# Loads, attention scratch, mixing and S5 norm rearranged ahead of a mixture of experts

## The diff under test

- The four early slabs of `ada_w` are asked for at once; the fourth goes to a buffer of its own. `s5_cmat_re` and `s5_b_re` are loaded once and copied on POOL. The rope angles are worked out earlier on DVE, and the q projection comes before the transposition of the S5 input operands on PE.
- In attention the scale and sign go into the q norm weight; the second map's exponentials stay in PSUM; each map has its own semaphore step for the maximum; the transposed probabilities have one bank in place of two; the normed output has a tile per token tile.
- The attention half of the mixing is done for all four tiles among the S5 output's steps, and times gate 1 plus x it waits in SBUF; the S5 half is added later, multiplied there by the S5 norm's factor of its token.
- The softmax of the gates moves behind the expert loop. The work on the expert biases is cut into pieces of 512 columns and waits for its loads alone.
- In the expert loop the products that look up rows (`rows(b + 3)`) come after the second transposition of the activations.

```diff
                 sp.dma_start(x_all[64 * k:64 * k + 64], x_v[k]).then_inc(s["x_loaded"], 16)

             def early_slab(n):
-                sp.dma_start(ring[:, n % RING].rearrange("p k n -> p (k n)").rearrange("p (k n) -> p k n", k=2),
-                             slab_src(n)).then_inc(ring_sem[n % RING], 16)
+                dst = ring[:, n].rearrange("p k n -> p (k n)").rearrange("p (k n) -> p k n", k=2) if n < RING else slab[0][:]
+                sp.dma_start(dst, slab_src(n)).then_inc(ring_sem[n] if n < RING else s["slab_loaded"], 16)

             def w_in_chunk(slot, col):
                 sp.dma_start(ring[:, slot], win_v[:, :, col * 512:(col + 1) * 512]).then_inc(ring_sem[slot], 16)
-            for n in range(RING):
+            for n in range(4):
                 early_slab(n)
-            sp.dma_start(adabc[:], I["ada_b"][0][0:2 * D].rearrange("(k p) -> p k", p=P)).then_inc(s["ada_b_loaded"], 16)
-            sp.dma_start(n1c[:], I["norm1_w"][0].rearrange("(k p) -> p k", p=P)).then_inc(s["ada_b_loaded"], 16)
-            sp.wait_ge(s["ada_mm"], 1)
-            early_slab(3)
             sp.wait_ge(s["ada_mm"], 2)
             w_in_chunk(U_SLOT, 3)
             sp.wait_ge(s["ada_mm"], 3)
             w_in_chunk(Q_SLOT, 0)
-            sp.wait_ge(s["ada_mm"], 4)
             w_in_chunk(K_SLOT, 1)
...
+            sp.wait_ge(s["scan_done"], 1)
+            sp.wait_ge(s["ada_row"], 3)
+            sp.wait_ge(s["mod_stored"], 32)
+            for t in range(NT):
+                for k in range(2):
+                    sp.dma_start(xr[64 * k:64 * k + 64, t, :], xv[2 * t + k]).then_inc(s["xr_loaded"], 16)
+            sp.wait_ge(s["pv_mm"], NT * HEADS)
+            for q in range(3):
+                sp.dma_start(bsrc[32 * q:32 * q + 32, 0:2048], I["mlp1_b"][0]).then_inc(s["bias_src"], 16)
+                sp.dma_start(bsrc[32 * q:32 * q + 32, 2048:3072], I["mlp2_b"][0]).then_inc(s["bias_src"], 16)
             sp.wait_ge(s["o_ev"], NT)
-            sp.wait_ge(s["mod_stored"], 32)
             sp.dma_start(mod[:].rearrange("p a d -> p (a d)"), dram["mod_rows"][0].partition_broadcast(P)).then_inc(s["mod_loaded"], 16)
...
             pool.dma_start(glub[:], I["s5_glu_b"][0].rearrange("(t p) -> p t", p=P)).then_inc(s["param_loaded"], 16)
             pool.dma_start(outw[:], I["s5_out_norm_w"][0].rearrange("(t p) -> p t", p=P)).then_inc(s["param_loaded"], 16)

+            pool.wait_ge(s["s5_nat"], 64)
+            pool.tensor_copy(CC[:, :, 2, :], CC[:, :, 0, :]).then_inc(s["nat_dup"], 1)
+            pool.tensor_copy(BB[:, 2, :], BB[:, 0, :]).then_inc(s["nat_dup"], 1)
             pool.wait_ge(s["ada_b_loaded"], 32)
             pool.wait_ge(s["ada_col"], 1)
...
                                pattern=[[1, P]], channel_multiplier=-1).then_inc(s["consts2"], 1)

             pool.wait_ge(s["bias_src"], 96)
-            pool.wait_ge(s["s5_done"], 4)
-            ch(pool.tensor_copy(bcat[:], bsrc[:]))
-            for q in (1, 2):
-                ch(pool.tensor_tensor(bsrc[32 * q:32 * q + 32], bsrc[32 * q:32 * q + 32],
-                                           bcat[32 * q:32 * q + 32], ALU.subtract))
+
+            parts = [slice(512 * p, 512 * p + 512) for p in range(6)]
+            for cc_ in parts:
+                ch.free(pool.tensor_copy(bcat[:, cc_], bsrc[:, cc_]))
             ch.sync()
...
             ch = Chain(act, s["act"])

             act.dma_start(ccol[:, 0, :], I["c"][0].rearrange("(t p) -> p t", p=P)).then_inc(s["c_loaded"], 16)
-            for k, n in enumerate(("s5_cmat_re", "s5_cmat_im", "s5_cmat_re")):
+            for k, n in enumerate(("s5_cmat_re", "s5_cmat_im")):
                 act.dma_start(CC[:, :, k, :], I[n][0].rearrange("d g c p -> (d g c) p")
-                              .rearrange("(t q) p -> q t p", q=P)).then_inc(s["s5_nat"], 16)
-            for k, n in enumerate(("s5_b_re", "s5_b_im", "s5_b_re")):
+                              .rearrange("(q t) p -> q t p", t=8)).then_inc(s["s5_nat"], 16)
+            for k, n in enumerate(("s5_b_re", "s5_b_im")):
                 act.dma_start(BB[:, k, :], I[n][0].rearrange("d g p c -> (d g) (p c)")).then_inc(s["s5_nat"], 16)
+            act.dma_start(adabc[:], I["ada_b"][0][0:2 * D].rearrange("(k p) -> p k", p=P)).then_inc(s["ada_b_loaded"], 16)
+            act.dma_start(n1c[:], I["norm1_w"][0].rearrange("(k p) -> p k", p=P)).then_inc(s["ada_b_loaded"], 16)
...
             def o_out(t):
                 act.wait_ge(s["o_tr"], t + 1)
-                if t == 0:
+                if t == 2:
                     act.wait_ge(s["kp_half"], 32 * STEPS)
-                act.activation(catT[:, 0:4, t * P:(t + 1) * P], bank[7][:].rearrange("p (k n) -> p k n", n=P),
+                act.activation(cat_a[t][:].rearrange("p k n -> p (k n)"), bank[7][:],
                                ACT.Identity).then_inc(s["o_ev"], 1)

             def probs_out(m):
                 act.wait_ge(s["a_tr"], m + 1)
                 if m >= 2:
                     act.wait_ge(s["pv_mm"], m - 1)
-                act.activation(aT[:, m % 2].rearrange("p k q -> p (k q)"), bank[4 + m % 2][:],
+                act.activation(aT[:, m % 2].rearrange("p k q -> p (k q)"), bank[4][:],
                                ACT.Identity).then_inc(s["a_ev"], 1)
             for n in range(NT * HEADS):
                 t, h = n // HEADS, n % HEADS
-                act.wait_ge(s["sc_max"], n + 1)
                 if n >= 2:
                     act.wait_ge(s["a_tr"], n - 1)
                 for c in range(2):
-                    act.activation(ee[:, n % 2, c, :], bank[2 * (n % 2) + c][:], ACT.Exp, scale=scale,
-                                   bias=att_s[:, n % 2, 2 + c:3 + c],
+                    act.wait_ge(s["sc_max"], 2 * n + c + 1)
+                    act.activation(score_bank(n, 1)[:] if c else ee[:, n % 2, :], score_bank(n, c)[:], ACT.Exp, scale=-1.0,
+                                   bias=att_s[:, n % 2, c:c + 1],
                                    accum_out=att_s[:, n % 2, 4 + c:5 + c]).then_inc(s["sc_exp"], 1)
                 if n >= 2:
...
             for n in (0, 2, 1, 3):
                 act.wait_ge(s["y_tr"], 1 + (0, 2, 1, 3).index(n))
                 act.activation(yT[:, n, :], bank[n][:], ACT.Identity).then_inc(s["y_ev"], 1)
+            def s_square(n):
+                act.wait_ge(s["s_act"], n + 1)
+                act.activation(sqT[:, n, :], sT[:, n, :], ACT.Square).then_inc(s["s_sq"], 1)
             for n in range(4):
                 act.wait_ge(s["g_mm"], n + 1)
                 if n == 0:
                     act.wait_ge(s["param_loaded"], 16 * 19)
-                act.activation(sT[:, n, :], bank[n][:], ACT.Sigmoid, bias=glub[:, n:n + 1]).then_inc(s["g_sig"], 1)
+                act.activation(bank[n][:], bank[n][:], ACT.Sigmoid, bias=glub[:, n:n + 1]).then_inc(s["g_sig"], 1)
+                if n:
+                    s_square(n - 1)
+            s_square(3)
             for n in range(4):
-                act.wait_ge(s["s_act"], n + 1)
-                act.activation(sqT[:, n, :], sT[:, n, :], ACT.Square).then_inc(s["s_sq"], 1)
+                act.activation(cat_s[:, n, :], sT[:, n, :], ACT.Identity, scale=outw[:, n:n + 1]).then_inc(s["s5_done"], 1)
             act.wait_ge(s["g_mm"], 5)
-            act.activation(gluw[:, 0, :], bank[0][:], ACT.Sqrt, scale=1.0 / 512, bias=sgn[:, 2:3]).then_inc(s["s_sq"], 1)
...
                 act.wait_ge(s["x1_ready"], t + 1)
-                act.dma_start(dram["x1_rows"][t * P:(t + 1) * P, :], x1[:, t % 2, :]).then_inc(s[f"x1_stored{t % 2}"], 16)
-                if t + 2 < NT:
...
-                act.activation(gat[:, t, :], mx8[:, 0:TOPK], ACT.Exp, bias=gs[:, 2:3], accum_out=gs[:, 0:1]).then_inc(s["g_exp"], 1)
...
                 ch(tt(O, O, bc(qk_s[:, 2, 0:8], 2, DV, [P, HEADS, DV]), ALU.mult))
                 ch(tt(O, O, bc(subw[:], 1, HEADS, [P, HEADS, DV]), ALU.mult))
                 dve.nop().then_inc(s["o_n"], 1)
-            ch(dve.tensor_scalar(subw[:], subw[:], 1.0 - LAMBDA_INIT, None, ALU.mult))
             dve.wait_ge(s["q_ev"], 8)
             for n in range(NT * HEADS + 1):
                 if n < NT * HEADS:
                     dve.wait_ge(s["sc_mm"], 2 * (n + 1))
                     for c in range(2):
-                        ch.free(dve.tensor_reduce(att_s[:, n % 2, c:c + 1], bank[2 * (n % 2) + c][:], AX.X, ALU.max))
-                    ch.sync()
-                    dve.tensor_scalar(att_s[:, n % 2, 2:4], att_s[:, n % 2, 0:2], -(QK ** -0.5), None,
-                                      ALU.mult).then_inc(s["sc_max"], 1)
+                        dve.tensor_reduce(att_s[:, n % 2, c:c + 1], score_bank(n, c)[:], AX.X, ALU.min).then_inc(s["sc_max"], 1)
                 if n >= 1:
                     m = n - 1
                     dve.wait_ge(s["sc_exp"], 2 * n)
                     rm = rr[:, (m // HEADS) % 2, m % HEADS, :]
                     ch(dve.reciprocal(rm, att_s[:, m % 2, 4:6]))
```

(180 more changed lines are left out.)

156 lines of the change are left out of this document (78 added, 78 removed).

## What the kernel has to compute

```python
c_act = silu(c)
mod = c_act @ ada_w + ada_b                      # 6 rows of 1024
sh1, sc1, g1, sh2, sc2, g2 = split(mod, 6)
h = rms_norm(x, norm1_w) * (1 + sc1) + sh1       # x: (512, 1024)
q, k, v, u = split(h @ w_in, 4)                  # 512 columns each
lam = exp(sum(lambda_q1 * lambda_k1)) - exp(sum(lambda_q2 * lambda_k2)) + lambda_init
# attention: 8 heads, two maps per head, head width 32, values 64 wide
q, k = rope(rms_norm(q, q_norm_w)), rope(rms_norm(k, k_norm_w))
p = softmax(q @ k.T * 32**-0.5)                  # for each of the two maps
a_out = rms_norm((p[0] - lam * p[1]) @ v, subln_w) * (1 - lambda_init)
# S5: bidirectional diagonal state-space model on u, 32 groups of 16 channels
for di in (0, 1):
    abar, bbar = discretise(s5_lambda[di], s5_log_step[di], s5_b[di])
    xs = scan(abar, u @ bbar, reverse=(di == 1))
    y += real(xs @ s5_cmat[di])
y = gelu(y + u * s5_d)
y = y * sigmoid(y @ s5_glu_w + s5_glu_b)
s_out = rms_norm(y, s5_out_norm_w)               # over 512 channels of a token
x = x + g1 * (concat[a_out, s_out] @ w_out)
# mixture of 32 experts, the 4 best of a token
h2 = rms_norm(x, norm2_w) * (1 + sc2) + sh2
logits = h2 @ router_w + router_b
top_vals, top_idx = top_k(logits, 4); gates = softmax(top_vals)
x = x + g2 * sum_over_4(gate * expert(h2))       # expert: h2 @ mlp1_w[e], clamped SwiGLU, @ mlp2_w[e]
```

## The kernel as it stood

| what | value |
|---|---|
| time, median of 3 (lowest to highest) | 1865.34 us (1863.36 to 1872.93) |
| time of the profiled execution | 1869.19 us |
| span in its profile | 1867.5 us |
| PE busy | 1505.7 us (81%) |
| DVE busy | 847.5 us (45%) |
| POOL busy | 527.4 us (28%) |
| ACT busy | 308.3 us (17%) |
| HBM traffic | 263 GB/s over the span |
| chain that ended last, share of the span | PE 50%, DMA 20%, SP queue 14%, DVE 11% |

### Profiler output for the unedited kernel

The page is one execution under the profiler, slowest core; times in us unless marked ns, Lnnn a source line. Parts: engine busy times, 40 slices in busy tenths (PEclk is TensorE's granted clock), DMA queues, the critical chain, the costliest instruction groups (busy, mean ns, idle before and its releaser), DMA issues.

```text
span 1867.5 us, 48585 instructions
## 1 busy us (share of the span) xinstructions
PE 1505.7 (81%) x19875; PEld 839.8 (45%) x19875; DVE 847.5 (45%) x1910; ACT 308.3 (17%) x838; POOL 527.4 (28%) x493
## 2 busy tenths in 40 slices
PE   0789989688755799999989899898788878976770
PEld 0446545246333455555545455455344434532330
DVE  2598396454455644444334343344233333331235
ACT  2232234144112111111111111111001101100000
POOL 2053998300240222232222222222112212211120
PEclk9899955578877899999999999899899989987785
DMA  9431320447346370437696998989999999999987
GB/s 218 180 45 30 127 58 1 115 178 228 120 158 226 114 290 20 160 153 307 266 391 266 409 367 349 409 349 408 408 408 408 408 409 408 408 409 408 409 320 272
DMA packets 145379, 495.59 MB, mean 265 GB/s; under 512 B 24072, under 2 KB 28308, under 8 KB 141216
## 3 DMA queue, kind: packets, MB, share of 16 engines
q1 hardware_dynamic: 130992, 468.04, 66.2%
q0 software_dynamic: 8416, 19.33, 3.0%
q10 hardware_dynamic: 5872, 6.82, 1.2%
HBM read 474.19 MB, written 17.84 MB: 263 GB/s over the span
## 4 chain that ended last, share of the span: by engine, by line
PE 50%; DMA 20%; SPq 14%; DVE 11%; ACT 2%; issue 2%; ACTq 1%; DVEq 0%; POOLq 0%
PE bank L1657 28%; DMA w_ring<-mlp_w 17%; SPq L401 13%; PE bank L1397 4%; PE bank L1551 2%; DMA b_nat<-s_b_re 2%; PE bank L1473 2%; PE bank L1482 1%; PE bank L1338 1%; PE bank L1676 1%; PE bank L1649 1%; DVE att_small L1079 1%; DVE in_ops L875 1%; DVE probs L1089 1%; PE bank L1637 1%
## 5 line engine op out<-in xcount | busy, mean ns | idle before, releaser
L1657 PE MATMUL bank<-w_ring,xs_T 128*32 128x256 f32 x10240 | 618.1, 394 | 60.6 <-DMA w_ring<-mlp_w 60.6
L1657 PEld LDWEIGHTS bank<-w_ring,xs_T 128*32 128x32 f32 x10240 | 333.7, 113 | 307.2 <-DMA w_ring<-mlp_w 94.3
L598 POOL DMA_INDIRECT xs<-h_rows,row_idx x82 | 189.5, 2311 | 763.6 <-DVE row_idx L1244 745.8
L1657 PE MATMUL bank<-w_ring,act_T 128*32 128x256 f32 x5120 | 336.2, 402 | 83.3 <-DMA w_ring<-mlp_w 59.8
L1262 DVE TENSOR_SCALAR glu<-bank 128x128 f32<-128x128 f32 x160 | 46.7, 292 | 546.1 <-PE bank L1657 546.1
L1657 PEld LDWEIGHTS bank<-w_ring,act_T 128*32 128x32 f32 x5120 | 154.9, 114 | 207.6 <-DMA w_ring<-mlp_w 57.6
L875 DVE TENSOR_TENSOR slot_onehot<-iota_slots,slots 128x2048 bf16<-128x2048 f32 x83 | 189.4, 2282 | 0.0
L619 POOL DMA_INDIRECT ys_rows<-y_rows_sb,row_idx x80 | 82.6, 1032 | 227.9 <-DVE y_rows_sb L1301 225.6
L854 ACT ACTIVATE sigmoid<-glu 128x128 f32<-128x128 f32 x160 | 48.9, 306 | 538.1 <-DVE glu L1262 538.1
L858 ACT ACTIVATE act_T<-bank 128x128 f32<-128x128 f32 x160 | 44.4, 278 | 502.8 <-PE bank L1676 502.8
L1397 PE MATMUL bank<-dense_ring,h_T 128*128 128x512 f32 x192 | 83.0, 593 | 0.7 <-ACT kpad L714 0.7
(11 more groups left out here) (329 smaller groups left out, 1595.6 us busy)
## 6 DMA issues: line engine op xcount, KB each, us to landing
w_ring<-mlp_w SPq DMA_DIRECT2D x384, 1024.0 KB, 18.9
ada_slab<-ada_w SPq DMA_DIRECT2D x8, 2048.0 KB, 8.1
dense_ring<-ada_w SPq DMA_DIRECT2D x4, 2048.0 KB, 28.0
dense_ring<-w_in SPq DMA_DIRECT2D x4, 2048.0 KB, 12.1
final_rows<-ys_rows SPq DMA_DIRECT2D x4, 2048.0 KB, 18.7
w_out<-w_out SPq DMA_DIRECT2D x2, 2048.0 KB, 10.4
x_all<-x SPq DMA_DIRECT2D x2, 1024.0 KB, 14.3
state_ir<-state_ri SPq DMA_DIRECT2D x4, 512.0 KB, 7.2
```

Source lines behind the costliest of these rows:

```text
L598: pool.indirect_dma_start(out=xs[:], out_offset=None, in_=h2_v, in_offset=bass.IndirectOffsetOnAxis(ap=idx[:, 0:1], axis=0), bounds_check= ...
L1657: last = mm(bk[BLK * j:BLK * j + BLK, 0:ZW], x(h0 + i), w[:, i, ZW * j:ZW * j + ZW], start=False, stop=(stop and i == 1))
```

## Forecast, written ahead of the run

The prediction took a chain through small stages up to 620 us, then the expert loop's weight stream, as the bound. Front 20, attention 25, mixing and router 25 us sum to 70 us, so 1795 us; it predicted 1793 us, range 1755 to 1825.

## On the chip

Faster: a run takes 3.6% less time than it did.

The changed kernel took 1800.05 us (median of 4 runs, 1794.2 to 1803.1) against 1865.92 us of the kernel before: a ratio of 0.9637, 95% interval 0.9602 to 0.9673, so 66 us less. The profiled execution's span was 1798.8 us, 68.7 us less than before.

What follows compares the result with a forecast made beforehand.

Steps and rivals of the forecast that it cites:

- Mixing and router: forecast 25 us: Mixing and router steps: 16 us from halved products, 5.1 us of table loads and some 4 us of VectorE work, together about 25 us.
- halved products: Router steps: the products between two router steps, 16.55 us, halve, twice, for 16 us.
- table loads: Router steps: table loads of 5.1 us leave with the gates' softmax.
- some vector work: Mixing and router: VectorE is spared some 4 us.
- Attention: forecast 25 us: Attention: the 14.7 us wait goes and about half of 18 us of TensorE gaps is won back, together about 25 us.
- about half of the gaps won back: Attention: earlier exponentials and a difference reading PSUM, beside a busy GpSimd, win back about half of 18 us of TensorE gaps.
- 14.7 us of TensorE waiting: Attention: the 14.7 us wait for the first attention output goes, as that no longer shares space with the S5 kernels.
- Front: forecast 20 us: Front: the 7.58 us slab wait goes, the S5 matrix load shortens, the earlier q projection gives 13 us; about 20 us.
- the fourth slab's wait: Front: the 7.58 us wait for the fourth slab of modulation weights, asked for only once a buffer came free, goes.
- VectorE's norms then set the pace, so I count half: Front: q projection, 27.47 us, runs while VectorE builds S5 operands; VectorE's norms limit the gain to half, 13 us.
- the strongest way to a slower end: Expert loop: moved row products delay each second down product, 1 us in 80 blocks, 80 us, to about 1875 us.
- savings ahead of the loop arrive at its end: Expert loop: bound by the weight stream and hardly touched, it passes on what earlier stages save almost whole.

## Review

### Why the prediction was right, and where its terms were not

The forecast was 1793 us, in a range of 1755 to 1825 us, and 1800.05 us were measured. The sum forecast was 70 us (which gives 1795 us, not 1793) and 66 us came, but the terms were wrong in both directions and made up for each other: that the sum came so close is luck.

**The main cause**, the largest that was measured, is that VectorE hardly waits beside GpSimd any more. Put back at the head of the router steps, GpSimd's bias work costs the changed kernel 13.7 us (1813.74 against 1800.05 us), and moved away alone it gives the kernel before 13.0 us (1854.60 against 1867.56 us). In attention, leaving out GpSimd's scan shortened the old kernel by 12.7 us (one execution, 1854.84 us against a median of 1867.49 us) and the changed one not at all (1801.01 us). The old attention by itself fell to 190.1 us, from 203.5 and 197.6 us in two profiles with the scan, so the scan was worth 8 to 13 us. Together that is some 21 to 27 of the 66 us. The mechanism is seen in single instructions: an addition of two 128x1024 tensors in SBUF took 5.9 us beside bias instructions of about 6 us and 1.23 us alone, and the weighted difference of attention 1253 ns beside the scan, 752 ns without it, and 751 ns beside it with one tensor in PSUM. The Trainium skill, "SBUF — State Buffer", section "Who interferes with whom", says that a VectorE instruction with two inputs in SBUF contends with a GpSimd instruction that reads SBUF, and one with at most one such input, outside the modes that use both ports, does not; the 1253, 752 and 751 ns agree.

**Mixing and router: forecast 25 us, measured 35.6 us** (4.9 in the mixing, 30.7 in the router steps). The forecast counted halved products, table loads and some vector work. It left out GpSimd's bias work, which ran beside the first router step: that step fell from 30.3 to 12.1 us, and the work is worth about 14 us, whether put back in the changed kernel or moved away in the old one. Without it some 22 us remain, near the forecast: the other three steps went from 56.1 to 43.6 us, by the chain of waits because TensorE's mixing no longer stands between two router products and the gates' softmax is gone; no run shows the share of each. The mixing itself gained only 4.9 us, for the products moved into it cost TensorE 9.0 us more there (busy 66.97 of 69.20 us, against 57.94 of 74.10 us). The load of the modulation rows took 22.11 us behind others and is on the chain there, but TensorE stood still for it for only 1.56 us.

**Attention: forecast 25 us, measured 16.6 us**, and between 18 and 23 us in the profiles of three kernels with the same attention. The step "about half of the gaps won back", some 10 us, was near the mark: 8 to 13 us were VectorE's waits beside the scan. The other term, 14.7 us of TensorE waiting, before products with `ada_w` slabs, for the first attention output, was too large. This idle time fell from 14.7 to 4.4 us, yet the chain of waits then goes through the load of a slab. With the scan left out of both kernels (one execution each) it fell from 11.1 to 3.1 us and attention from 190.1 to 183.4 us, so this wait, the earlier exponentials and the third bank of scores are worth about 7 us together; how they share it was not tried.

**Front: forecast 20 us, measured 2.8 us.** The first steps held: the fourth slab's wait went, the u projection began 9.1 us earlier (69.2 against 78.3 us) and the q projection ended 23.4 us earlier (126.0 against 149.4 us). The step that failed is "VectorE's norms then set the pace, so I count half". VectorE idled 19.3 us, because ScalarE has the squares of q behind sixteen copies of operands that TensorE transposes only after the whole q projection. With two squares put ahead of those copies the k projection started at 152.3 instead of 162.5 us and the kernel took 1791.48 us, about 8.6 us less (attention began 7.4 us earlier in its profile, though the 95% intervals of the two kernels' ratios overlap). A reordering on one engine was given back by the program order of the next.

**Expert loop: forecast no change, and named as the strongest way to a slower end; measured 13 us less.** The fear was that the moved row products would delay each second down product by 1 us. They fill a wait: TensorE had stood idle there for ScalarE's copy, 0.37 us at a time and 23.5 us over the loop, and where the loop does not wait for weights a block went from 12.57 to 12.26 us. With them put back alone the kernel took 1809.14 us, 9.1 us more, and its loop 1185.5 us against 1168.7 us. The forecast that savings ahead of the loop arrive at its end held: the 55.6 us arrived whole, with the stream at 400 GB/s and a transfer share of 1.01 as before.

The three measured parts (bias work 13 to 14, scan 8 to 13, row products 9 us) make 30 to 36 of the 66 us. By the traces most of the rest lies in the last three router steps (12.5 us), the rest of attention (4 to 9 us), the mixing (4.9 us) and the front (2.8 us); how the changes made there share these was not taken apart on the chip.

### What to carry to other kernels

Look at GpSimd's row beside any VectorE instruction whose time varies between equal shapes: the shortest of them is its real price, and moving the neighbour, or one of the two tensors into PSUM, can buy back the difference where the instruction lies on the chain. Before counting on an earlier product, follow its result to the next engine and read what stands ahead of it in that engine's program. And small independent work belongs where an engine waits for a copy in every round of a loop, not where its operands happen to be ready first.

### What was not expected of the hardware

- The wait beside GpSimd goes by the length of GpSimd's instruction, not by VectorE's: the addition of 1.23 us took 1.86 us beside pieces of 1.29 us in the mean and 6.36 us beside instructions of about 6 us. GpSimd waits in turn: of those pieces the longest took 2.13 us, beside such an addition, and the median 1.15 us. The Trainium skill, "SBUF — State Buffer", section "SBUF: two separate sides", says that whoever starts first keeps the ports for the whole instruction; these times agree.
- An instruction on a single column waits as well: the factor of the difference, 128x1 with all inputs in SBUF, took 659 ns in the mean in the kernel before and 220 ns without the scan.
- The load of the modulation rows took 22.11 us with `w_out`, x and the bias rows, about 7 MiB, asked for in the 13 us before it (the transfer engines' share was 1.04 from 415 to 440 us), and 7.1 us before the change, where SyncE had asked for nothing else in the 11 us ahead of it.
